# A hybrid two-branch layer on eight cores: branch results kept in six blocks instead of seven, the seventh made by VectorE

## What was changed

The branch results are stored and loaded as six blocks, without block 2. VectorE makes block 2 of a side in SBUF, block 0 + block 1 over 128 x 4096 bf16, once both are loaded, in its own order just ahead of the first quad of that side and half (128, 130, 144, 146). The product that reads block 2, the third of the quad, waits for this sum. Block 1 is loaded fourth on a side; it was sixth. The blocks' issues are spread anew between the gate loads.

```diff
--- before.py
+++ after.py
@@ -113,7 +113,7 @@
     lnb_t = nc.dram_tensor("lnb", [1, D], F32, kind="ExternalInput")
     out_d = nc.dram_tensor("out", [TOK, D], F32, kind="ExternalOutput").ap()
     mx_d = nc.dram_tensor("mx_s", [16, 128, 4, 512], F32).ap()
-    y_d = nc.dram_tensor("y_s", [4, 128, 7, 8, 512], BF16).ap()
+    y_d = nc.dram_tensor("y_s", [4, 128, 6, 8, 512], BF16).ap()
     g_d = nc.dram_tensor("g_s", [32, 128, 4, 512], F32).ap()
     wo_s = nc.dram_tensor("wo_s", [16, 128, 4096], BF16).ap()
     wf_s = nc.dram_tensor("wf_s", [4, 128, 8192], BF16).ap()
@@ -165,7 +165,7 @@
 
     MXB = view(T_O, 8192, F32, "p (s t) -> p s t", s=4)
     UB = view(T_O + 12288, 8192, F32, "p (s t) -> p s t", s=4)
-    YS = view(T_O + 20512, 9216, BF16, "p (s t) -> p s t", s=9)
+    YS = view(T_O + 20512, 8192, BF16, "p (s t) -> p s t", s=8)
     SZ = [view(T_O + 30720 + i * 2048, 2048, F32) for i in range(2)]
     HB = [view(T_O + i * 8200, 8200, F32) for i in range(2)]
     TMP = view(T_O + 16400, 4096, F32)
@@ -245,6 +245,7 @@
     s_um = nc.alloc_semaphore("s_um")
     s_y = nc.alloc_semaphore("s_y")
     s_yn = nc.alloc_semaphore("s_yn")
+    s_y2 = nc.alloc_semaphore("s_y2")
     s_ys = nc.alloc_semaphore("s_ys")
     s_hp = nc.alloc_semaphore("s_hp")
     s_ha = nc.alloc_semaphore("s_ha")
@@ -366,7 +367,7 @@
             else:
                 e.wait_ge(s_gv, 127) if q == 0 else e.wait_ge(s_mx, 63)
             if ysrc:
-                e.wait_ge(s_yb[s][2], ysrc)
+                e.wait_ge(s_y2, 2 * ((q - 128) // 16) + s + 1)
             e.wait_ge(s_ws, 5 * (w - NV) + 2)
             product(b11(q), SUMS[sums_of(w)][:, 0], mov[2])
             if q < 2:
@@ -616,7 +617,7 @@
                                        op0=ALU.mult, op1=ALU.add).then_inc(s_mx, 1)
 
 
-        def y_slot(k): return (1, 8, 7, 0)[k]
+        def y_slot(k): return (1, 7, 6, 0)[k]
 
         def y_tile(n, k, qz, a):
             e.wait_ge(s_con, 4 * qz + k + 1)
@@ -626,11 +627,17 @@
 
         def y_sums(n):
             e.wait_ge(s_y, 4 * n + 4)
-            e.tensor_tensor(out=YS[:, 2, :], in0=YS[:, 0, :], in1=YS[:, 1, :], op=ALU.add).then_inc(s_yn, 1)
-            e.tensor_tensor(out=YS[:, 3, :], in0=YS[:, 7, :], in1=YS[:, 1, :], op=ALU.subtract).then_inc(s_yn, 1)
-            e.tensor_tensor(out=YS[:, 4, :], in0=YS[:, 8, :], in1=YS[:, 0, :], op=ALU.subtract).then_inc(s_yn, 1)
-            e.tensor_tensor(out=YS[:, 5, :], in0=YS[:, 0, :], in1=YS[:, 7, :], op=ALU.add).then_inc(s_yn, 1)
-            e.tensor_tensor(out=YS[:, 6, :], in0=YS[:, 8, :], in1=YS[:, 1, :], op=ALU.add).then_inc(s_yn, 1)
+            e.tensor_tensor(out=YS[:, 2, :], in0=YS[:, 6, :], in1=YS[:, 1, :], op=ALU.subtract).then_inc(s_yn, 1)
+            e.tensor_tensor(out=YS[:, 3, :], in0=YS[:, 7, :], in1=YS[:, 0, :], op=ALU.subtract).then_inc(s_yn, 1)
+            e.tensor_tensor(out=YS[:, 4, :], in0=YS[:, 0, :], in1=YS[:, 6, :], op=ALU.add).then_inc(s_yn, 1)
+            e.tensor_tensor(out=YS[:, 5, :], in0=YS[:, 7, :], in1=YS[:, 1, :], op=ALU.add).then_inc(s_yn, 1)
+
+
+        def y_sum11(br, tp, q):
+            for b in range(2):
+                e.wait_ge(s_yb[br][b], 16 * (tp + 1))
+            e.wait_ge(s_q, 7 * q + 3)
+            e.tensor_tensor(out=XRF[br][2], in0=XRF[br][0], in1=XRF[br][1], op=ALU.add).then_inc(s_y2, 1)
 
 
         def conv_of(j, tp, c): return 2 * (2 * j + tp) + 1 - c
@@ -855,6 +862,9 @@
             c11(q)
         for q in range(128, NQ):
             u, b, r = (q - 128) // 4, (q // 2) % 2, q % 2
+            if (q - 128) % 16 in (0, 2):
+                tp, br = (q - 128) // 16, q // 2 % 2
+                y_sum11(br, tp, ((124, 127), (141, 143))[tp][br])
             begin(q)
             c22(q)
             for k, (c, t) in enumerate(TILES):
@@ -1027,22 +1037,22 @@
             e.dma_start(out=MXB, in_=mx_d[n]).then_inc(s_mxl, 16)
 
         def store_y(n):
-            e.wait_ge(s_yn, 5 * (n + 1))
+            e.wait_ge(s_yn, 4 * (n + 1))
             br, m = divmod(n, 16)
             i, tp = divmod(m, 2)
-            e.dma_start(out=y_d[br * 2 + tp][:, :, i, :], in_=YS[:, 0:7, :]).then_inc(s_ys, 16)
+            e.dma_start(out=y_d[br * 2 + tp][:, :, i, :], in_=YS[:, 0:6, :]).then_inc(s_ys, 16)
 
 
         def gate_at(w, ee, tp): return q_g(2 * ee + w, tp) - 96
 
 
-        Y_ORDER = (0, 3, 2, 5, 4, 1, 6)
+        Y_ORDER = ((0, 1), (3, 2), (5, 4), (1, 6), (4, 5), (6, 7))
 
         def load_y(br, tp, q, at):
-            b = Y_ORDER[at]
+            b, used = Y_ORDER[at]
             e.wait_ge(s_ys, 16 * (16 * br + 14 + tp + 1))
-            e.wait_ge(s_q, 7 * q + at + 1)
-            e.dma_start(out=XR[br][b], in_=y_d[br * 2 + tp][:, b]).then_inc(s_yb[br][b], 16)
+            e.wait_ge(s_q, 7 * q + used)
+            e.dma_start(out=XR[br][b], in_=y_d[br * 2 + tp][:, b if b < 2 else b - 1]).then_inc(s_yb[br][b], 16)
 
         def load_og(b, r, k, u):
             tp, pr = divmod(u, 4)
@@ -1074,26 +1084,26 @@
                     load_og(0, 0, k, 0)
 
             if 123 <= q < 127:
-                for at in ((0, 1), (2, 3), (4, 5), (6,))[q - 123]:
+                for at in ((0, 1), (2, 3), (4,), (5,))[q - 123]:
                     load_y(0, 0, 124, at)
             if q == 126:
-                for at in range(4):
+                for at in range(3):
                     load_y(1, 0, 127, at)
         e.wait_ge(s_q, 7 * 128)
         for k in range(4):
             load_og(0, 1, k, 0)
-        load_y(1, 0, 127, 4)
+        load_y(1, 0, 127, 3)
         e.wait_ge(s_gs[0], 16 * 16)
         for k in range(4):
             load_og(1, 0, k, 0)
+        load_y(1, 0, 127, 4)
         load_y(1, 0, 127, 5)
-        load_y(1, 0, 127, 6)
         e.wait_ge(s_gs[1], 16 * 16)
         for k in range(4):
             load_og(1, 1, k, 0)
         for u in range(8):
             if u == 3:
-                for at in range(7):
+                for at in range(6):
                     load_y(0, 1, 141, at)
             if u == 7:
                 e.wait_ge(s_q, 7 * 158)
@@ -1113,7 +1123,7 @@
                     load_y(1, 1, 143, 0)
                     load_y(1, 1, 143, 1)
                 elif u == 3:
-                    for at in range(2, 7):
+                    for at in range(2, 6):
                         load_y(1, 1, 143, at)
                     for k in range(4):
                         load_og(1, 0, k, 4)
```

## The program it belongs to

```python
# x: (2, 8192, 2048) f32; D_MODEL = 2048; W_in gives nine groups of 2048 columns
p = x @ W_in                                   # uA vA zA xB cB bB zB gA gB
ya = chunked_sgu(uA, vA, ...) * silu(zA)       # branch A result, (2, 8192, 2048)
yb = short_gated_conv(xB, cB, bB, ...) * silu(zB)   # branch B result
merged = sigmoid(gA + ba) * (ya @ W_oa) + sigmoid(gB + bb) * (yb @ W_ob)
x = layer_norm(2 ** 0.25 * x + merged @ W_out)
```

## The kernel as it stood

| | |
|---|---|
| three timed runs, us | 2504.37, 2626.68, 2972.34 (median 2626.68) |
| profiled execution: its own time / its span, us | 2492.26 / 2490.7 |
| granted TensorE clock, all cores | 0.991 to 0.994 |
| TensorE busy | 2419.2 us, 97% |
| VectorE busy | 1668.8 us, 67% |
| TensorE waits that a `y_s` load ended | 19.3 us in 6 waits, longest 5.1 us |
| `y_s` stores | 32 of 896 KB |
| `y_s` loads | 28 of 1024 KB, 21.1 us from issue to landing (median) |

### Its profile

How to read it: one execution, slowest core, us unless ns; L and a number is a source line. 1 busy time by engine, 2 the same in 40 slices (tenths; PEclk the granted TensorE clock), 3 DMA queues, 4 the chain that set the end, 5 groups by cost and what they waited for, 6 DMA issues and landing times.

```text
span 2490.7 us, 38586 instructions; the slowest of 8 cores (2478.7 to 2490.7 us)
## 1 busy us (share of the span) xinstructions
PE 2419.2 (97%) x12747; PEld 1207.5 (48%) x12804; DVE 1668.8 (67%) x2749; ACT 503.4 (20%) x781; POOL 339.8 (14%) x313
## 2 busy tenths in 40 slices
PE   5999999999999999999999999999998998999998
PEld 4899644444444444444444444444443443444443
DVE  2688767666676876876877764444457886884755
ACT  1122233333312112122121122222210000000212
POOL 2111121221100000000000000000002222221432
PEclk9999999999999999999999999999999999999999
DMA  9744545445446556465543244454597599568652
GB/s 161 146 103 103 150 122 138 115 112 140 104 80 120 99 100 123 92 109 106 101 84 79 43 123 116 138 152 119 162 304 244 171 314 298 197 215 292 222 200 85
DMA packets 102929, 366.45 MB, mean 147 GB/s; under 512 B 8528, under 2 KB 45520, under 8 KB 72912
## 3 DMA queue, kind: packets, MB, share of 16 engines
q0 software_dynamic: 19920, 151.01, 31.2%
q1 hardware_dynamic: 73824, 204.04, 24.3%
q10 hardware_dynamic: 8992, 8.92, 1.0%
HBM read 368.13 MB, written 130.02 MB: 200 GB/s over the span
## 4 chain that ended last, share of the span: by engine, by line
PE 91%; DMA 7%; SPq 1%; DVE 1%; issue 1%; POOL 0%; ACT 0%; DVEq 0%; ACTq 0%; POOLq 0%
PE ps L293 74%; PE ps L420 9%; PE ps L310 7%; DMA arena<-y_s 2%; DMA mx_s<-arena 2%; DMA arena<-xT 1%; DMA arena<-wf_s 1%; SPq L1052 1%; PE ps L331 1%; PE ps L324 0%; DVE arena L672 0%; DVE arena L613 0%; DVE arena L911 0%; PE ps L401 0%; POOL arena L927 0%
## 5 line engine op out<-in xcount | busy, mean ns | idle before, releaser
L293 PE MATMUL ps<-arena 128*128 128x512 bf16 x8924 | 1941.7, 380 | 23.8 <-DMA arena<-y_s 19.3
L293 PEld LDWEIGHTS ps<-arena 128*128 128x128 bf16 x8960 | 875.2, 98 | 1082.0 <-issue 34.8
L563 DVE TENSOR_TENSOR arena<-arena 128x1024 bf16<-128x1024 bf16 x480 | 331.4, 733 | 12.1 <-DMA arena<-wo_s 10.0
L310 PE MATMUL ps<-arena 128*128 128x256 bf16 x2048 | 231.2, 276 | 27.8 <-DMA arena<-xT 27.1
L310 PEld LDWEIGHTS ps<-arena 128*128 128x128 bf16 x2048 | 201.8, 99 | 54.1 <-issue 28.8
L420 PE MATMUL ps<-arena 128*128 128x512 bf16 x1003 | 221.9, 381 | 5.3 <-DMA arena<-wf_s 4.2
L430 ACT ACTIVATE arena<-ps 128x512 f32<-128x512 f32 x160 | 95.5, 597 | 603.4 <-PE ps L293 603.2
L575 DVE TENSOR_TENSOR arena<-ps,arena 128x512 f32<-128x512 f32 x160 | 109.6, 685 | 123.5 <-PE ps L293 122.9
L921 POOL DMA_DIRECT2D arena<-w_q x64 | 34.8, 544 | 1146.7 <-PE ps L293 1108.6
L585 DVE TENSOR_TENSOR ps<-arena,ps 128x512 f32<-128x512 f32 x160 | 111.3, 696 | 93.8 <-PE ps L293 84.6
L580 DVE TENSOR_TENSOR arena<-arena,ps 128x512 f32<-128x512 f32 x160 | 110.0, 687 | 93.9 <-PE ps L293 83.4
(11 more groups left out here) (62 smaller groups left out, 1016.2 us busy)
## 6 DMA issues: line engine op xcount, KB each, us to landing
arena<-w_q POOLq DMA_DIRECT2D x64, 1024.0 KB, 10.9
g_s<-arena SPq DMA_DIRECT2D x32, 1024.0 KB, 6.7
arena<-g_s SPq DMA_DIRECT2D x128, 256.0 KB, 10.7
arena<-wo_s POOLq DMA_DIRECT2D x32, 1024.0 KB, 10.6
y_s<-arena SPq DMA_DIRECT2D x32, 896.0 KB, 6.2
arena<-y_s SPq DMA_DIRECT2D x28, 1024.0 KB, 21.1
mx_s<-arena SPq DMA_DIRECT2D x64, 256.0 KB, 3.8
arena<-mx_s SPq DMA_DIRECT2D x16, 1024.0 KB, 6.6
```

What stands on the lines that cost most here:

```text
L293: m = e.matmul(out, lhs[:, k], rhs[:, k], start=(k == 0 and not more), stop=(k == 7), skip_group_check=more)
L310: m = e.matmul(ps[:, n % 4, 0:256], xk[:, c // 2, k // 2, (c % 2) * 128:(c % 2 + 1) * 128], wv[:, k, :], start=(k == 0), stop=(k == KC - 1))
L563: e.tensor_tensor(out=SUMF[sums_of(w)][:, k], in0=plainf(w, ai, aj), in1=plainf(w, bi, bj), op=op).then_inc(s_ws, 1)
```

## On the chip

New time over old: 0.9948, so faster.

| | before | after |
|---|---|---|
| time, median of 5 runs, us | 2626.68 | 2489.56 |
| lowest of the 5, us | 2501.19 | 2486.53 |
| ratio after / before, 95% interval | | 0.9948 [0.9934, 0.9961] |
| profiled execution, span of the slowest core, us | 2490.7 | 2484.6 |
| TensorE waits ended by `y_s` loads / by VectorE's sum, us | 19.3 / none | 3.0 / 9.9 |

The medians hold runs in which cores were granted a lower clock (2831 and 2674 us among the five after); the ratio compares only the others. The kernel became 0.52% faster, 13 us of 2500, where 3 us were forecast. The profiled execution of the kernel before took 2492.26 us, 7 us less than the fastest of its 25 timed runs (2499.13), so the traces can show the gain as too small; that of the changed kernel, 2486.53 us, is one of its timed runs.

The account below looks back on a forecast made before the run. TensorE, busy 97% of the span, was taken as the bound. Quad 130's gain of 2 to 5 us, quad 146's 0 or 1 us loss and small waits in 128 and 144 summed to 3 us faster: 2500 us, range 2480 to 2600.

Parts of the forecast that it names:

- Only TensorE's waits for branch blocks can be won: TensorE is busy 97% of the span; the change acts on its 19.3 us of waits in quads 130 and 146.
- fewer sums and smaller stores: The y sums VectorE no longer makes and the smaller stores were held to be off TensorE's path.
- Quad 130: First quad of side 1, first half: block 1 lands some 4.3 us earlier, at about 1869.8; gain 2 to 5 us.
- Quad 146: Side 1, second half: block 1 at about 2081, sum ends near 2084, old quad end kept; gain 0 or loss 1 us.
- Quads 128 and 144: Blocks are there in time, but the sum stands behind the previous quad's last combination: up to 1 us of wait each.
- VectorE's sum as the price of the change: The third product now needs block 1 and VectorE's sum, 4 x 0.73 = 2.9 us at most.
- If block 1 lands 5 us late: VectorE waits in order, so the next quads' weight sums and combinations slip; kernel some 10 us slower, at about 2510.

## Looking back

### Why the prediction missed the size of the gain

The main cause of the result is that for each half of the tokens two 1 MB loads fewer, one for each side, go through DMA engines that have no time left: putting both back into the changed kernel, and nothing else, lengthened quads 128 to 159 by 14.1 us (403.7 against 389.6, the kernel before 399.6; from quad 128's mark to quad 159's, a mark being the start of ScalarE's evacuation of a quad's first product, means of the eight cores) and made the run as slow as before (ratio 0.9995 [0.9954, 1.0037]). Against these 14 us stand 4 us by the traces for the earlier need of block 1 and VectorE's sum, which no timed run confirms. The net, 10 us in the traces, agrees with the timed 0.52% [0.39, 0.66] at the low end of its interval.

That the loads pile up is seen in the share of busy DMA engines, the last figure but one of these rows (from and to, length in us; busy time and count of TensorE's matmuls, its weight loads, VectorE, ScalarE and GpSimd; granted clock, DMA share, GB/s), for the 52 us ahead of quad 146, before and after:

```profile
2020.00:2072.00 52.00, 51.41 (x235) 23.29 (x239) 39.29 (x60) 2.39 (x4) 13.06 (x13) 1.00 1.00 326
```

```profile
2020.00:2072.00 52.00, 51.31 (x238) 22.98 (x237) 44.23 (x65) 2.39 (x4) 14.94 (x13) 1.00 0.99 325
```

It is 0.99 or 1.00 on every core of both kernels. GpSimd's loads of weight slabs share these engines: the page gives its queue 31.2% of the 16 engines' time over the span of before, and SyncE's 24.3%. The loads that were put back went onto SyncE's queue alone, so the runs do not separate the place in that queue from the sum of all bytes: whether a megabyte less on GpSimd's queue would have done the same was not tried.

Point by point:

- *Only TensorE's waits for branch blocks can be won, 19.3 us in quads 130 and 146.* Right for all that the traces show. The gain between quads 128 and 159 lies in quads 130 and 144 to 147; the other quads have the same length, and quad 128 starts no earlier for the fewer sums and smaller stores before it. 2 or 3 us there would be hidden by the spread between executions.
- *Quad 130: one block fewer ahead, TensorE stops after two products for the sum until about 32.6 us after quad 128's mark (1872.7 - 1840.1), and the quad gains 2 to 5 us.* Right in the size, and in the mechanism up to the sum: TensorE went on at 32.1 us (1874.79 - 1842.69), and the quad went from 25.8 to 22.5 us, a gain of 3.3. After the sum the path differs: block 4 was expected at 1878 and came at 1880.7 on the same scale (1883.32 less 2.6), and block 6, expected to end the last wait, was there when it was read.
- *Quad 146: block 1 comes second after the first two, at about 2081, and the gain is 0 or a loss of 1 us.* This is the step that failed. Block 1 landed by 2074.7 in a trace whose quad 128 starts 2.6 us later: 232.0 us after that mark instead of 240.9. Quads 144 to 147 gained 6.7 us. The prediction counted side 1's own missing block, so that block 1, now read before blocks 4 and 6, is fourth of its side and not fifth, but took the landing times of before as if nothing else had left the queue. (It also put the landings 3.5 us apart; from the third to the last of the seven blocks they are 4.1 us apart, (2092.1 - 2075.7) / 4.) With the DMA engines busy throughout, side 0's loads are not through when side 1's are issued. Counting the megabytes issued since side 0's first block of that half, block 2 was the twelfth before (7 of side 0, 1 of gates, 2 of side 1, 1 of gates, itself), and block 1 is the twelfth after (6, 1, 2, 1, block 5, itself). So block 1 lands where block 2 landed: 235.6 us after quad 128's mark, less the 2.4 that quad 130 had gained by then on these two cores, is 233.2; measured 232.0. Over the three cores of before and the four of after that waited for these blocks it is 234.5 less 3.3, so 231.2, against 230.2. On the other four cores of after block 1 was there before VectorE came to it, and on seven of the eight blocks 4 and 6 came ahead of their need (the eighth waited 0.4 us). With side 0's load alone put back, quad 146 waited 3.9 us longer behind side 1's sum and quads 128 to 159 grew from 389.6 to 395.0 us; with side 1's alone, to 399.8.
- *Quads 128 and 144: up to 1 us each for the sum.* Nearly right: quad 128 lost nothing, quad 144 1.0 us and quad 145 0.2. The sum took 2.28 us, where 2.9 was set as the upper bound from sums a quarter as long.
- *VectorE's sum as the price of the change.* Its price was not where it looked. Without the sums and the waits for them quads 128 to 159 took 391.7 us, not less than the 389.6 with them. In quad 130 the wait for the sum took the place of a part of the wait for block 4; in quad 146 TensorE then waited for `y_s` loads instead (1.1 to 5.2 us).
- *If block 1 lands 5 us late, the kernel ends 10 us slower.* It did not land late. That a late block 1 costs more than before is borne out by the traces: with both loads back, quads 144 to 147 took 63.7 us, 4.2 more than in the kernel before, whose quad needs block 1 only for its sixth product. The timed runs do not resolve this.

The Trainium skill, "DMA: Bandwidth & Descriptors", section "Queues, rings and completion order", states that on each DMA engine the descriptors of a ring are consumed in ring order. By that, every load behind a removed one moves forward, whichever buffer it is for; the runs fit this, by 3.9 us at quad 146 for the 1 MB of side 0, and 0.7 us at quad 130. They do not tell the order in the ring from the sharing of the engines.

The Trainium skill, "VectorE: DVE Perf Modes", section "The perf-mode tier table (the rule you actually need)", lets a bf16 add of two SBUF operands go at two elements a cycle. Together with the formula (N+151)/0.96 ns, which its section "The TRN2 errata — SBUF-src ops pay a fixed extra latency per instruction" has for fp32 adds of N elements, taken with N = 2048 for 4096 elements at two a cycle, that is an estimate of 2.29 us; the trace agrees, with 2.28 to 2.29 us.

### What to carry to other kernels

When a transfer is taken out while the DMA engines are busy without a gap (share 0.99 or 1.00 here), count the bytes ahead of each later transfer across buffers and stages, and not only within the group the transfer belonged to. A load then takes over the landing time of the one with the same count, to about 1 us for the one load on which it was tried here; where the first half's loads went out, side 0's megabyte moved side 1's quad by only 0.7 us. Weigh an added engine operation against what the next wait would have been: the four sums here, 2.3 us each, together with the earlier need of block 1, cost nothing net (389.6 us with them, 391.7 without), since another load then ended the same quads. With the bytes ahead of it unchanged, the early need of the late block and the sum cost some 4 us by the traces.

### What the runs showed of the hardware that was not expected

Where a wait stands matters beside how long it is, through TensorE's clock. In quad 130 the whole wait of TensorE, on the slowest core of each kernel, was 10.0 us in two pieces before, with one of the seven products between them and two left; 9.3 us in two pieces in the changed kernel, with two products between them and three left; and 10.85 us in one piece, with three products left, in the changed kernel without VectorE's sum. The granted clock over 24 us (the columns as in the rows of the DMA share above), on the slowest core of the kernel before, of the changed kernel, and of the one without the sum, in this order:

```profile
1866.00:1890.00 24.00, 13.82 (x47) 5.18 (x46) 14.13 (x22) 0.00 (x0) 3.79 (x3) 0.79 0.91 296
```

```profile
1866.00:1890.00 24.00, 14.68 (x59) 5.88 (x57) 14.48 (x21) 0.60 (x1) 3.84 (x4) 0.86 0.87 270
```

```profile
1866.00:1890.00 24.00, 13.15 (x50) 5.27 (x49) 11.61 (x18) 0.60 (x1) 1.78 (x2) 0.72 0.95 311
```

Over the eight cores it is 0.72 to 0.79 before, 0.86 to 0.90 in the changed kernel and 0.72 to 0.79 without the sum. In 4 us slices it goes down to 0.50, the 1.2 GHz of the two levels, behind a wait, and is back at 1.00, 2.4 GHz, behind work. In the changed kernel the two products between its waits run at 0.50 and 0.90, and the slice in which block 4 lands has 1.00; without the sum the slices behind block 4's landing still have 0.50. From block 4's landing to the first product of the next quad it is 7.7 us in the one and 9.4 in the other, as means of the cores. So work that is ready and runs in the middle of a wait can bring the clock back before the work that is late; by the length of that stretch it did on five of the seven cores that waited over 0.5 us for block 4 (7.2 or 7.3 us; the other two 8.8 and 8.9). The Trainium skill, "TensorE: Matmul & The Clock Gate", section "What's actually happening", has the same two levels; the slices of these traces agree with it.
